# Squares of two chunks added by GpSimd ahead of the LayerNorm sums, with three smaller changes, in an eight-core diffusion backbone

**Profiler page.** The page is one execution under the profiler, slowest core; times in us unless marked ns, Lnnn a source line. Parts: engine busy times, 40 slices in busy tenths (PEclk is TensorE's granted clock), DMA queues, the critical chain, the costliest instruction groups (busy, mean ns, idle before and its releaser), DMA issues.

```text
span 1639.3 us, 32728 instructions; the slowest of 8 cores (1623.5 to 1639.3 us)
## 1 busy us (share of the span) xinstructions
PE 1498.5 (91%) x12268; PEld 739.1 (45%) x12268; DVE 701.1 (43%) x1257; ACT 779.3 (48%) x1281; POOL 323.1 (20%) x389
## 2 busy tenths in 40 slices
PE   1899888899999998999988999999998999999995
PEld 0444332333335545546555545465444444344444
DVE  0246644644544854420323448521142348522227
ACT  0646347646451648025070646723334356842347
POOL 1045613100001535000101026400010115200011
PEclk9999988999999999999999999999999999999998
DMA  9977721068527339724224433325233444454402
GB/s 177 274 161 135 115 44 27 1 115 142 89 45 180 65 66 150 134 52 79 54 53 79 78 59 71 61 43 103 55 56 76 78 78 76 103 131 77 78 1 103
DMA packets 23735, 146.03 MB, mean 89 GB/s; under 512 B 2464, under 2 KB 5024, under 8 KB 8096
## 3 DMA queue, kind: packets, MB, share of 16 engines
q0 software_dynamic: 16848, 120.99, 41.0%
q1 hardware_dynamic: 6736, 22.97, 4.2%
HBM read 250.25 MB, written 10.49 MB: 159 GB/s over the span
## 4 chain that ended last, share of the span: by engine, by line
PE 73%; ACT 8%; issue 7%; DMA 6%; DVE 4%; POOL 2%; ACTq 0%; DVEq 0%; POOLq 0%; SPq 0%
PE ps L677 31%; PE ps L687 21%; PE ps L711 7%; PE ps L733 4%; DMA RING<-W 3%; ACT ps L803 2%; PE ps L701 2%; PE ps L658 2%; PE ps L633 2%; PE ps L614 1%; PE ps L660 1%; DMA ARENA<-masks 1%; PE ps L699 1%; ACT HS L752 1%; ACT HP L846 1%
## 5 line engine op out<-in xcount | busy, mean ns | idle before, releaser
L677 PE MATMUL ps<-ARENA,RING 128*128 128x512 bf16 (+2 forms) x2368 | 478.1, 355 | 9.7 <-issue 5.6
L677 PEld LDWEIGHTS ps<-ARENA,RING 128*128 128x128 bf16 x2368 | 226.9, 98 | 231.5 <-issue 29.8
L1083 POOL DMA_DIRECT2D RING<-W x111 | 61.5, 555 | 971.6 <-PE ps L677 336.3
L687 PE MATMUL ps<-HS,RING 128*128 128x352 bf16 (+1 forms) x1280 | 236.0, 340 | 8.2 <-ACT ARENA L805 7.7
L687 PE MATMUL ps<-HP,RING 128*128 128x512 bf16 x1024 | 237.0, 381 | 4.0 <-DVE ARENA L989 2.2
L803 ACT ACTIVATE ps<-ps,VEC 128x512 f32<-128x512 f32 (+1 forms) x224 | 134.5, 601 | 185.6 <-PE ps L687 183.0
L1008 DVE SCALAR_TENSOR_TENSOR ARENA<-ps,COEF,ARENA 128x352 f32<-128x352 f32 (+2 forms) x208 | 128.8, 631 | 218.8 <-PE ps L677 218.7
L1008 DVE SCALAR_TENSOR_TENSOR RP<-ps,COEF,RP 128x512 f32<-128x512 f32 x160 | 119.2, 749 | 159.3 <-PE ps L677 159.0
L687 PEld LDWEIGHTS ps<-HS,RING 128*128 128x128 bf16 x1280 | 123.4, 98 | 113.9 <-issue 15.2
L779 ACT ACTIVATE ARENA<-ps 128x1024 bf16<-128x1024 f32 (+1 forms) x132 | 119.8, 908 | 105.4 <-PE ps L633 104.9
L813 ACT ACTIVATE ARENA<-ARENA 128x512 bf16<-128x512 f32 (+2 forms) x120 | 62.4, 540 | 199.3 <-PE ps L701 151.0
(11 more groups left out here) (108 smaller groups left out, 1604.0 us busy)
## 6 DMA issues: line engine op xcount, KB each, us to landing
RING<-W POOLq DMA_DIRECT2D x111, 1024.0 KB, 9.8
ARENA<-xT SPq DMA_DIRECT2D x3, 1408.0 KB, 15.4
ARENA<-xS SPq DMA_DIRECT2D x1, 4224.0 KB, 19.5
yP<-RP SPq DMA_DIRECT2D x8, 512.0 KB, 7.8
RP<-xP SPq DMA_DIRECT2D x1, 2048.0 KB, 16.9
RP<-xP POOLq DMA_DIRECT2D x1, 2048.0 KB, 47.3
ARENA<-xH SPq DMA_DIRECT2D x1, 2048.0 KB, 24.7
yS<-ARENA SPq DMA_DIRECT2D x4, 512.0 KB, 2.7
```

Source lines behind the costliest of these rows:

```text
L677: i = pe.matmul(ps[:, b, 0:tw], slot[:, kc, m % 4 * 128:(m % 4 + 1) * 128], src[:, kc, c0:c0 + tw], start=kc == 0, stop=kc == 7)
L687: i = pe.matmul(ps[:, b, 0:tw], slot[:, kc, m % 4 * 128:(m % 4 + 1) * 128], H[s][:, kc, a0:a0 + tw], start=kc == 0, stop=kc == 7)
```

**Timings so far.**

| | before |
|---|---|
| time, median of 3 (us) | 1637.91 (1635.86 to 1639.95) |
| the profiled execution (us) | 1641.02, span 1639.3 |
| TensorE busy | 1498.5 us, 91% |
| VectorE busy | 701.1 us, 43% |
| ScalarE busy | 779.3 us, 48% |
| GpSimd busy | 323.1 us, 20% |
| chain that ended last | TensorE 73%, ScalarE 8%, issue 7%, DMA 6%, VectorE 4%, GpSimd 2% |

**Task.**

```python
def layer_norm(x, g, b):
    xf = x.astype(jnp.float32)
    mu = jnp.mean(xf, axis=-1, keepdims=True)
    var = jnp.mean(jnp.square(xf - mu), axis=-1, keepdims=True)
    y = (xf - mu) * lax.rsqrt(var + LN_EPS)
    return (y * g + b).astype(x.dtype)

def post_norm_update(x, sub_out, gate, g, b):
    return layer_norm(DN_ALPHA * x + gate * sub_out, g, b)

def sq_relu_mlp(h, w1, b1, w2, b2):
    return jnp.square(jax.nn.relu(h @ w1 + b1)) @ w2 + b2

# layer 0: attention; layer 1: convolution module
#   conformer_conv: GLU -> depthwise conv of width 31 -> layer_norm -> swish -> linear
# after either:
yp = post_norm_update(yp, op, g1p, ln1_g[i], ln1_b[i])
ys = post_norm_update(ys, os_, g1s, ln1_g[i], ln1_b[i])
yp = post_norm_update(yp, sq_relu_mlp(modulate(yp, sh2p, sc2p), *mw), g2p, ln2_g[i], ln2_b[i])
ys = post_norm_update(ys, sq_relu_mlp(modulate(ys, sh2s, sc2s), *mw), g2s, ln2_g[i], ln2_b[i])
```

**Change tried.**

- The two squares of a pair are written in float32, added by GpSimd, and go to TensorE as one matmul instead of two; GpSimd adds the squares first, then the chunks themselves. The bf16 buffers of either sum go from four to two.
- The masks get an address of their own, and are loaded with the latent attention's context keys, before section C.
- Weight pieces whose load falls within the taps, or up to twelve steps ahead of them, come in four transfers of two chunks each.
- "nrm" becomes two steps: "nsub" subtracts, and "nrm" multiplies a little later in the list.

```diff
--- before.py
+++ after.py
@@ -196,7 +196,7 @@
     plan += [(first + c * r1 + lag, ("st", key, c)) for c in range(8)]
     end = first + 7 * r1 + lag
     plan += [(end + 1, ("var", key)), (end + 2, ("rstd", key))]
-    plan += [(end + 3 + p * 2 * r2, ("nrm", key, p)) for p in range(4)]
+    plan += [x for p in range(4) for x in ((end + 3 + p * 2 * r2, ("nsub", key, p)), (end + 3 + p * 2 * r2 + 0.9 * r2, ("nrm", key, p)))]
     plan += [(end + 3 + c // 2 * 2 * r2 + 2.2 + c % 2 * 0.9 * r2, ("use", key, c)) for c in range(8)]
     if key[1] in ("wo", "mlp0", "pw2"):
         plan += [(end + 3 + p * 2 * r2 + 3.6, ("res", key, p)) for p in range(4)]
@@ -351,6 +351,9 @@
 
 STEPS, SLOT, BEFORE, LAST_USE = place_pieces(schedule())
 
+TAPS = [[n for n, x in enumerate(STEPS) if x[:2] == ("tap", s)] for s in range(2)]
+IN_PARTS = {x[1] for n, x in enumerate(STEPS) if x[0] == "load" and any(taps[0] - 12 <= n <= taps[-1] for taps in TAPS)}
+
 
 def build_program(known=None):
     nc = bass.Bass("TRN2", target_bir_lowering=False)
@@ -426,11 +429,13 @@
     ROPE = view(X0 + 49152, [2, 1536], F32)
     ACC = view(X0 + 49152, [8, 512], F32)
     ADAT = view(X0 + 63488, [4, 32], F32)
-    ZB = [view(X0 + 18432 + i * 1024, [512], BF16) for i in range(4)]
-    ZQ = [view(X0 + 22528 + i * 1024, [512], BF16) for i in range(4)]
+
+    ZB = [view(X0 + 18432 + i * 1024, [512], BF16) for i in range(2)]
+    ZQ = [view(X0 + 20480 + i * 1024, [512], BF16) for i in range(2)]
+    SQ = [view(X0 + 22528 + i * 2048, [512], F32) for i in range(2)]
     SG = [view(X0 + 18432 + i * 2048, [512], F32) for i in range(2)]
     RSTD = [view(X0 + 26624 + i * 2048, [512], F32) for i in range(2)]
-    MASKS = view(X0 + 47616, [4, 128], BF16)
+    MASKS = view(X0 + 64000, [4, 128], BF16)
     HID = [view(X0 + 30720, [8, NTOK[s]], BF16) for s in range(2)]
 
     def vcol(name, i=0):
@@ -462,8 +467,6 @@
     NEXT = {"wo": ("mlp0", 1), "mlp0": ("pw1", 2), "pw2": ("mlp1", 3)}
     KEY_ORDER = [x[1] for x in STEPS if x[0] == "sq" and x[2] == 0]
     KEY_NO = {key: n for n, key in enumerate(KEY_ORDER)}
-    CHUNKS = [(x[1], x[2]) for x in STEPS if x[0] == "sq"]
-    CHUNK_NO = {x: n for n, x in enumerate(CHUNKS)}
     PAIRS = [(x[1], x[2] // 2) for x in STEPS if x[0] == "sq" and x[2] % 2 == 1]
     PAIR_NO = {x: n for n, x in enumerate(PAIRS)}
     SC_ORDER = [(x[1], x[2]) for x in STEPS if x[0] == "sc"]
@@ -504,7 +507,7 @@
     den_set, den_ln, rec_set, ao_set = signal("den_set"), signal("den_ln"), signal("rec_set"), signal("ao_set")
     lin_mm, acc_set = signal("lin_mm"), signal("acc_set")
     hid_mm, relu_set, hid_a, hid_d = signal("hid_mm"), signal("relu_set"), signal("hid_a"), signal("hid_d")
-    ln_sq, ln_cp, ln_mm, ln_msq, ln_var = signal("ln_sq"), signal("ln_cp"), signal("ln_mm"), signal("ln_msq"), signal("ln_var")
+    ln_sq, ln_qs, ln_cp, ln_mm, ln_msq, ln_var = signal("ln_sq"), signal("ln_qs"), signal("ln_cp"), signal("ln_mm"), signal("ln_msq"), signal("ln_var")
     ln_lg, ln_rstd, ln_sub, ln_out = signal("ln_lg"), signal("ln_rstd"), signal("ln_sub"), signal("ln_out")
     gate_mm, val_mm, gate_set, up_set, up_zero = signal("gate_mm"), signal("val_mm"), signal("gate_set"), signal("up_set"), signal("up_zero")
     tap_mm, conv_set, swish_set, fin_set = signal("tap_mm"), signal("conv_set"), signal("swish_set"), signal("fin_set")
@@ -689,16 +692,17 @@
 
             elif kind == "st":
                 _, key, c = step
-                tw, no = width(key), CHUNK_NO[(key, c)] % 4
-                if c == 0:
+                if c % 2 == 0:
+                    continue
+                tw, no = width(key), PAIR_NO[(key, c // 2)] % 2
+                if c == 1:
                     pair = bank("st")
                     st_banks = (banks.fill(q, pair[0], ("ln1", key), (ln_sub, key + (7,))), banks.fill(q, pair[1], ("ln2", key), (ln_var, key)))
                 q.wait_ge(const_set, "meanw")
-                if c % 2 == 1:
-                    q.wait_ge(ln_cp, key + (c // 2,))
-                    pe.matmul(ps[:, st_banks[0], 0:tw], MEANW, ZB[PAIR_NO[(key, c // 2)] % 4][:, 0:tw], start=c == 1, stop=c == 7)
-                q.wait_ge(ln_sq, key + (c,))
-                pe.matmul(ps[:, st_banks[1], 0:tw], MEANW, ZQ[no][:, 0:tw], start=c == 0, stop=c == 7).then_inc(*ln_mm.on(key + (c,)))
+                q.wait_ge(ln_qs, key + (c // 2,))
+                pe.matmul(ps[:, st_banks[1], 0:tw], MEANW, ZQ[no][:, 0:tw], start=c == 1, stop=c == 7)
+                q.wait_ge(ln_cp, key + (c // 2,))
+                pe.matmul(ps[:, st_banks[0], 0:tw], MEANW, ZB[no][:, 0:tw], start=c == 1, stop=c == 7).then_inc(*ln_mm.on(key + (c,)))
 
             elif kind == "glu":
                 _, s, t, m = step
@@ -806,11 +810,12 @@
 
             elif kind == "sq":
                 _, key, c = step
-                tw, no = width(key), CHUNK_NO[(key, c)]
+                tw, no = width(key), PAIR_NO[(key, c // 2)]
                 q.wait_ge(*z_written(key, c))
-                if no >= 4:
-                    q.wait_ge(ln_mm, CHUNKS[no - 4][0] + (CHUNKS[no - 4][1],))
-                act.activation(ZQ[no % 4][:, 0:tw], z_of(key, c), AF.Square).then_inc(*ln_sq.on(key + (c,)))
+                if no >= 1:
+                    before, pair = PAIRS[no - 1]
+                    q.wait_ge(ln_qs, before + (pair,))
+                act.activation(SQ[c % 2][:, 0:tw], z_of(key, c), AF.Square).then_inc(*ln_sq.on(key + (c,)))
 
             elif kind == "var":
                 key = step[1]
@@ -1014,14 +1019,17 @@
                 q.wait_ge(ln_msq, key)
                 dve.tensor_tensor(rstd, ps[:, banks.of(("ln2", key)), 0:tw], rstd, ALU.subtract).then_inc(*ln_var.on(key))
 
-            elif kind == "nrm":
+            elif kind == "nsub":
                 _, key, p = step
-                tw = width(key)
-                mean, rstd = ps[:, banks.of(("ln1", key)), 0:tw], RSTD[KEY_NO[key] % 2][:, 0:tw]
+                mean = ps[:, banks.of(("ln1", key)), 0:width(key)]
                 q.wait_ge(ln_rstd, key)
                 for c in (2 * p, 2 * p + 1):
                     z = z_of(key, c)
                     dve.tensor_tensor(z, z, mean, ALU.subtract).then_inc(*ln_sub.on(key + (c,)))
+
+            elif kind == "nrm":
+                _, key, p = step
+                rstd = RSTD[KEY_NO[key] % 2][:, 0:width(key)]
                 for c in (2 * p, 2 * p + 1):
                     z = z_of(key, c)
                     q.wait_ge(ln_sub, key + (c,))
@@ -1080,17 +1088,21 @@
                 if p in HOLD:
                     q.wait_ge(k_out, "k")
                     q.wait_ge(v_out, "v")
-                pool.dma_start(out=RING[SLOT[p]], in_=W[PIDX[p.split(".")[0]]]).then_inc(*w_in[SLOT[p]].on(p, 16))
+                src = W[PIDX[p.split(".")[0]]]
+                if p in IN_PARTS:
+
+                    for c in range(0, 6, 2):
+                        pool.dma_start(out=RING[SLOT[p]][:, c:c + 2, :], in_=src[:, c:c + 2, :]).then_inc(*w_in[SLOT[p]].on((p, c), 16))
+                    pool.dma_start(out=RING[SLOT[p]][:, 6:8, :], in_=src[:, 6:8, :]).then_inc(*w_in[SLOT[p]].on(p, 16))
+                else:
+                    pool.dma_start(out=RING[SLOT[p]], in_=src).then_inc(*w_in[SLOT[p]].on(p, 16))
                 if p == "kv":
 
                     pool.dma_start(out=RP[:, 1, :, :], in_=xP[:, 1, :, :]).then_inc(*xp_in[1].on("x", 16))
-
-            elif step == ("sec", "C"):
-                q.wait_ge(pv_mm, ("pv", 0, len(KEYS[0]) - 1))
-                pool.dma_start(out=MASKS, in_=masks_d).then_inc(*mask_in.on("masks", 16))
 
             elif kind == "preph":
                 q.wait_ge(prep_h, (1, "qkv", 2, 7))
+                pool.dma_start(out=MASKS, in_=masks_d).then_inc(*mask_in.on("masks", 16))
                 pool.dma_start(out=KC, in_=kctx_d).then_inc(*kc_in.on("kc", 16))
                 pool.dma_start(out=VC, in_=vctx_d).then_inc(*vc_in.on("vc", 16))
                 q.wait_ge(k_copy, ("k", 0, 1, 1))
@@ -1118,12 +1130,14 @@
             elif kind == "sq" and step[2] % 2 == 1:
                 _, key, c = step
                 tw, no = width(key), PAIR_NO[(key, c // 2)]
+                if no >= 2:
+                    before, pair = PAIRS[no - 2]
+                    q.wait_ge(ln_mm, before + (2 * pair + 1,))
+                q.wait_ge(ln_sq, key + (c,))
+                pool.tensor_tensor(ZQ[no % 2][:, 0:tw], SQ[0][:, 0:tw], SQ[1][:, 0:tw], ALU.add).then_inc(*ln_qs.on(key + (c // 2,)))
                 q.wait_ge(*z_written(key, c - 1))
                 q.wait_ge(*z_written(key, c))
-                if no >= 4:
-                    before, pair = PAIRS[no - 4]
-                    q.wait_ge(ln_mm, before + (2 * pair + 1,))
-                pool.tensor_tensor(ZB[no % 4][:, 0:tw], z_of(key, c - 1), z_of(key, c), ALU.add).then_inc(*ln_cp.on(key + (c // 2,)))
```

(1 more changed line is left out.)

**Forecast.** The prediction took TensorE, busy 91% of the span, to bound the kernel. Matmuls -17.7, masks -10, parted transfers -2, normalisation 0 and GpSimd's latency +6 summed to about -24 us: 1614 us, range 1600 to 1629.

**Outcome.** New time over old: 1.0090, so slower.

The changed kernel took 1653.95 us, against 1638.93 us of the kernel before: ratio 1.0090, 95% interval 1.0068 to 1.0112. It is slower by some 15 us; forecast were 1614 us and a range of 1600 to 1629.

What follows compares the result with a forecast made beforehand.

Steps and rivals of the forecast that it cites:

- the term of +6 us for GpSimd's latency: At the norms' sums, mainly 352-column tiles: statistics come about 1.9 us later, mostly covered, adding 6 us of TensorE waiting.
- the other way: At the norms' sums: the 1.9 us is uncovered once in each of 23 norms, 44 us, giving 1652 us; slower 0.06.
- The removed matmuls: In TensorE's chain: half of the 184 squares' matmuls go, 0.22 us each at 512 columns, about 17.7 us off the path.

**Why the prediction was wrong.**

**The cause.** GpSimd's additions, which now stand in series between ScalarE's squares and TensorE, hold TensorE longer than the matmuls they replace. The squares' part of the change, forecast to gain 11.7 us (17.7 us of matmuls less 6 us of waiting), cost 28 us: with the squares put back as before and the other three parts kept, the kernel took 1625.8 us instead of 1654.0. With everything kept, but GpSimd's additions of squares and of chunks cut to 32 columns, it took 1610.5 us, 43.5 us less. In the profiles of core 6 the changed kernel and the one with narrow additions, which have the same matmuls, differ by 55.7 us (1651.8 and 1596.1). TensorE's idle before the sums makes 29.4 us of that: 49.2 us in the changed kernel (46.4 for GpSimd, 2.8 for VectorE) and 19.8 with narrow additions; it was 18.8 us in the kernel before. Its busy time makes 23.9 us (1495.0 and 1471.1), and with it goes a lower clock, 0.973 instead of 0.987. In the two stretches that lose 28 us against the kernel before, 917.5 to 1043.7 and 1348.1 to 1424.4 us, the granted clock is 0.95 and 0.91, where it was 1.00. Its two levels here are 1.00 (2.4 GHz) and 0.50 (1.2 GHz), so about a tenth and a fifth of these stretches ran at the lower one, as from 960.9 to 967.7 us, right behind a wait of 3.52 us.

**The step that failed** is the term of +6 us for GpSimd's latency. The prediction had the right chain: a square and two additions instead of one, so a pair's sums can start about 1.9 us later. It took most of that as covered, since the sums stand "about three linear steps behind their chunk, 5.5 us at 512 columns". That holds for steps of 512 columns (1.83 us). Where the norms of one stream run under the linear layers of the other, a 512-column norm stands among 352-column steps of 1.28 us: three are 3.8 us. Between a square and its sum the list leaves only two of them (the lag of 2 in the kernel's function for a norm), 2.55 us, and a square with two additions takes 0.62 + 2 x 1.28 = 3.2 us. A pair of chunks comes every 2.55 us, too, while GpSimd needs 2 x 1.28 us for it. Nothing is left for the rest of its queue (the scaling of the previous norm's residual, 0.77 us each) nor for a slower addition. TensorE takes its work in order, so each late sum holds the whole linear layer, and it waits for the squares and again for the chunks. The term should have been some 46 us in place of 6, if the matmuls saved the 17.7 us forecast: the squares' part cost 28 us net of what they saved. The prediction named this outcome as the other way, at 1652 us for one uncovered latency in each norm, and gave it 6 in 100. That its figure is so near the 1654 us measured is in part luck: the loss spread over fewer norms, with more per norm (the norm that starts its sums at 961 us loses 8.2 us, several others nothing), and the clock, which it didn't count, is part of it.

**Latency or throughput.** With the sums of seven tiles put two steps later in the list, GpSimd's work unchanged, the ratio to the kernel before fell from 1.0090 to 1.0003; with GpSimd adding the chunks ahead of the squares, beside ScalarE's square, to 1.0019. So either order alone gives back 11 to 14 us of the 28, with the same additions: that much is a matter of when, not of how much. 40.4 us of idle before the sums were left in the first of these runs, so the order tried there isn't enough; whether a longer distance would bring the rest was not tried, nor were both orders together, nor four buffers in place of two.

**What was right.** The masks were put at 10 us: alone they gave 11 (ratio 0.9931, interval 0.9907 to 0.9954). The removed matmuls were put at 17.7 us, and no run measured them alone. The nearest is the step from the kernel with the squares put back, 1625.8 us, to the one with narrow additions, 1610.5: 15.3 us less, with the same idle before the sums (19.0 and 19.2 us on the slowest cores). It agrees with the forecast, but holds what cutting the chunks' additions gave as well. The two-step normalisation and the parted transfers were put at 0 and 2 us: together no effect can be told (masks with both: 0.9897, interval 0.9839 to 0.9955). The idle at the taps which the transfers were supposed to shorten was 11.0 us before and 13.6 us after.

**Alone and together.** The squares' part alone made the kernel before slower, 1664.3 us, ratio 1.0147 (1.0108 to 1.0186); the other parts without it faster, 1625.8 us. One of four parts hid the gain of the rest.

**What to carry to other kernels.**

A matmul that is threaded into a busy stream costs little (0.22 us at 512 columns); work moved off TensorE onto an engine that adds two tiles in 1.28 us is only free if its result is there when TensorE reaches it, since TensorE waits in order. So measure the distance in the steps that really lie between, with their widths in that stretch, and against the queue of the helper there, with its slowest durations; an average of 27% busy says nothing of a stretch where it is over 50% and has a chain of two. When such a part is added, move the consumer in the list with it, and start the addition that needs no predecessor first.

**What the runs showed of the hardware.**

VectorE and GpSimd slow each other, depending on the operands. VectorE's multiplication of two SBUF tiles of 512 columns takes 719 ns when GpSimd's additions are cut to 32 columns (first line below), 810 ns in the kernel before (second line) and 910 ns in the changed one; its subtraction, with one operand in PSUM, takes 677 to 679 ns in all three.

```profile
L1036 DVE TENSOR_TENSOR RP<-RP,ARENA 128x512 f32<-128x512 f32 x64 | 43.4, 719 | 0.0
...
L1028 DVE TENSOR_TENSOR RP<-RP,ARENA 128x512 f32<-128x512 f32 x64 | 49.3, 810 | 0.0
```

One by one in the changed kernel on core 6, the 79 multiplications of 512 columns with next to nothing of GpSimd's beside them take 681 ns on average, the 22 that run beside GpSimd's operations for nearly their whole time 1104 ns; for subtractions the two are 679 and 676 ns. At 973 us of the changed kernel two multiplications together take 2.57 us while GpSimd's additions take 1.69 and 1.72 us instead of 1.28. The Trainium skill says so in "SBUF — State Buffer", section "Who interferes with whom": a VectorE instruction with two SBUF inputs contends with a GpSimd instruction that reads SBUF, and one with at most one SBUF input does not, outside of its two-port modes. The traces agree, by the numbers just given.

A weight piece in four transfers isn't there sooner by much: a whole piece landed 9.8 us (median) after its issue, a quarter of one 6.4 us after its own, and each of the four issues holds GpSimd for 0.55 us. By an estimate from these three the last quarter lands some 8 us after the first issue. The two medians are of different stretches of the same kernel, so this is a rough comparison.
